# One hybrid diffusion step: final norm's moments on ScalarE, filling products among the first modulation tiles, level masks loaded later

## The edit

- The final norm's moments: VectorE combines all three tiles first and then writes the three results. ScalarE sums each row (`Identity` with an accumulated output), makes the negative mean, sums the squares about it and takes the root, for each tile (`end_moments`). Its large outputs go to a part of `fy` that is read no more.
- Modulation: the turn of a tile comes right behind the tile, not behind the next tile's matmuls. Ahead of the third tile stand 8 filling products (`keep_running`) and ahead of the fourth 5, on data that is there; behind the fourth tile's turn there are 4 in place of 6.
- The level masks (128 x 1536 float32) are issued by GpSimd behind the small inputs, which wait for the third modulation tile, and no longer ahead of them; VectorE's conversion of them moves into `front`.
- ScalarE, not GpSimd, waits for the outputs at the end.

```diff
@@ gpsimd
-            pool.wait_ge(par_in, 16 * (N_PAR_DMAS - N_PAR2))
-            pool.dma_start(level, a["level"]).then_inc(level_in, 16)
             pool.wait_ge(mod_mm, 3)
...
                 if l == 0:
                     for part in range(SMALL_PARTS):
                         small_inputs(0, part)
+                    pool.wait_ge(head_mm, DEPTH)
+                    pool.dma_start(level, a["level"]).then_inc(level_in, 16)
...
-            pool.wait_ge(v_out, 16 * DEPTH)
-            pool.wait_ge(k_out, 16 * DEPTH)
-            pool.wait_ge(s_out, 32 * DEPTH)
-            pool.wait_ge(y_out_s, 16 * NT)
@@ tensor
-                    for i in range(MOD_FIRST + 1):
-                        if i < MOD_FIRST:
-                            mod_rows(0, i, bank[0])
-                        if i >= 1:
-                            mod_turn(0, i - 1, 0, bank[1])
+                    for i in range(MOD_FIRST):
+                        keep_running(bank[0], (0, 0, 8, 5)[i])
+                        mod_rows(0, i, bank[0])
+                        mod_turn(0, i, 0, bank[1])
...
                     pe.wait_ge(modt_cp, MOD_FIRST)
-                    keep_running(bank[0], 6)
+                    keep_running(bank[0], 4)
@@ scalar
+            def end_moments(t):
+                away = fy[:, 2 * t, :]
+                act.wait_ge(end_h, t + 1)
+                act.activation(away, h[:, t, :], ACT.Identity, accum_out=norm_in[:, t, 0, 0:1]).then_inc(end_sum, 1)
+                act.wait_ge(end_sum, t + 1)
+                act.activation(norm_mv[:, t, 0:1], norm_in[:, t, 0, 0:1], ACT.Copy, scale=-1.0 / D).then_inc(end_mean, 1)
+                act.wait_ge(end_mean, t + 1)
+                act.activation(away, h[:, t, :], ACT.Square, bias=norm_mv[:, t, 0:1],
+                               accum_out=norm_in[:, t, 0, 1:2]).then_inc(end_sq, 1)
+                act.wait_ge(end_sq, t + 1)
+                act.activation(norm_rs[:, t:t + 1], norm_in[:, t, 0, 1:2], ACT.Sqrt, bias=eps[:, 2:3],
+                               scale=1.0 / D).then_inc(ln_rt, 1)
...
-                    if t > 0:
+                    if t > 0 and l + 1 < DEPTH:
                         deviation(k, t - 1)
-                        if l + 1 < DEPTH:
-                            modulated(k, t - 1)
-                deviation(k, NT - 1)
+                        modulated(k, t - 1)
+                    if t > 0 and l + 1 == DEPTH:
+                        end_moments(t - 1)
                 if l + 1 < DEPTH:
+                    deviation(k, NT - 1)
                     modulated(k, NT - 1)
+                else:
+                    end_moments(NT - 1)
             for t in range(NT):
                 act.wait_ge(y_up_s, t + 1)
                 dst = y_prompt[0] if t == 0 else y_sample[0, (t - 1) * P:t * P]
                 act.dma_start(dst, h[:, t, :]).then_inc(y_out_s, 16)
+            act.wait_ge(v_out, 16 * DEPTH)
...
+            act.wait_ge(y_out_s, 16 * NT)
@@ vector
-            dve.wait_ge(level_in, 16)
-            link(dve.tensor_copy(lev[:, :, :, :].rearrange("p a b n -> p (a b n)"), level))
...
             def result_rows(k, t):
                 dve.wait_ge(n2_in, 32 * DEPTH)
-                dve.wait_ge(mv_up, NT * (k - 1) + t + 1)
-                link(stt(h[:, t, :], h[:, t, :], norm_mv[:, t, 0:1], rows_end[:, 0, :], ALU.subtract, ALU.mult))
+                dve.wait_ge(end_sq, t + 1)
+                link(stt(h[:, t, :], h[:, t, :], norm_mv[:, t, 0:1], rows_end[:, 0, :], ALU.add, ALU.mult))
...
             def front(l):
                 dve.memset(run[:, :, 0:1], 0.0)
+                if l == 0:
+                    dve.wait_ge(level_in, 16)
+                    link(dve.tensor_copy(lev[:, :, :, :].rearrange("p a b n -> p (a b n)"), level))
...
                 for t in range(NT):
                     experts_in(l, t)
-                    moments(k, t)
                     if l + 1 < DEPTH:
+                        moments(k, t)
                         normal_rows(k, t)
                     else:
+                        dve.sem_inc(end_h, 1)
+                if l + 1 == DEPTH:
+                    for t in range(NT):
                         result_rows(k, t)
```

More of the change, by code:

```diff
@@ L453, in build @@
         first_up = sem("first_up")
+        end_h, end_sum, end_mean, end_sq = sem("end_h"), sem("end_sum"), sem("end_mean"), sem("end_sq")
         x_init = sem("x_init")
@@ L2074, in _ @@
                 act.dma_start(dst, h[:, t, :]).then_inc(y_out_s, 16)
+            act.wait_ge(v_out, 16 * DEPTH)
+            act.wait_ge(k_out, 16 * DEPTH)
+            act.wait_ge(s_out, 32 * DEPTH)
+            act.wait_ge(y_out_s, 16 * NT)
         @block.vector
```

## The program it belongs to

```python
def layer_norm(x, g, b):
    mu = jnp.mean(x, -1, keepdims=True)
    var = jnp.mean(jnp.square(x - mu), -1, keepdims=True)
    return (x - mu) * lax.rsqrt(var + LN_EPS) * g + b

def trunk_layer(h, cond, lp, rope, ctx_k, ctx_v, s0):      # DEPTH = 2 of these
    mod = (jax.nn.silu(cond) @ lp['w_mod'] + lp['b_mod'])[:, None, :]   # w_mod: 1024 x 6144
    sh1, sc1, g1, sh2, sc2, g2 = jnp.split(mod, 6, axis=-1)
    u = h * (1.0 + sc1) + sh1
    m, k, v, s_final = mixing_sublayer(u, lp, rope, ctx_k, ctx_v, s0)   # RWKV-7, attention, pooling
    h = layer_norm(ALPHA * h + g1 * m, lp['ln1_g'], lp['ln1_b'])
    u = h * (1.0 + sc2) + sh2
    f = hier_moe(u, lp)                                                 # 16 experts, two per token
    h = layer_norm(ALPHA * h + g2 * f, lp['ln2_g'], lp['ln2_b'])
    return h, k, v, s_final
```

## Where the time went without the edit

| what | before |
|---|---|
| median of three runs | 1124.96 us |
| the profiled execution, its own time | 1128.52 us |
| its span in the profile | 1126.7 us |
| PE busy | 982.9 us (87%) |
| DVE busy | 491.5 us (44%) |
| ACT busy | 322.7 us (29%) |
| POOL busy | 126.4 us (11%) |

### One profiled run, no edit

The page is one execution under the profiler, slowest core; times in us unless marked ns, Lnnn a source line. Parts: engine busy times, 40 slices in busy tenths (PEclk is TensorE's granted clock), DMA queues, the critical chain, the costliest instruction groups (busy, mean ns, idle before and its releaser), DMA issues.

```text
span 1126.7 us, 28565 instructions
## 1 busy us (share of the span) xinstructions
PE 982.9 (87%) x12572; PEld 595.5 (53%) x12572; DVE 491.5 (44%) x1291; ACT 322.7 (29%) x751; POOL 126.4 (11%) x164
## 2 busy tenths in 40 slices
PE   3899998999979999999659999899997989999920
PEld 2866665777744753333157666577774464333300
DVE  0103776355664344331163337645557443434126
ACT  1231116445511321121133311464551132121120
POOL 1200000213000011221100000012300001111110
PEclk9999998999989799999969999899998999999975
DMA  9976645301094739999547765000106375899851
GB/s 353 335 225 232 241 149 231 109 4 49 5 261 150 280 116 325 392 373 367 177 184 233 281 209 190 19 3 4 49 5 198 139 280 173 320 384 376 315 179 56
DMA packets 144568, 224.44 MB, mean 199 GB/s; under 512 B 20700, under 2 KB 98761, under 8 KB 143616
## 3 DMA queue, kind: packets, MB, share of 16 engines
q1 hardware_dynamic: 131712, 185.61, 48.3%
q0 software_dynamic: 10592, 29.64, 7.1%
q10 hardware_dynamic: 2128, 7.21, 1.6%
HBM read 216.73 MB, written 21.14 MB: 211 GB/s over the span
## 4 chain that ended last, share of the span: by engine, by line
PE 40%; DVE 5%; DMA 2%; ACT 2%; issue 2%; DVEq 0%; ACTq 0%; POOLq 0%; SPq 0%
PE bank L1563 7%; PE bank L1300 5%; PE bank L1467 4%; PE bank L1589 4%; PE bank L1307 3%; PE bank L1347 1%; PE bank L1068 1%; PE bank L1058 1%; PE bank L1212 1%; PE bank L1050 1%; DMA region<-y_rows 1%; PE bank L1547 1%; DMA y_rows<-region,row_out 1%; ACT region L1682 1%; PE bank L1115 1%
## 5 line engine op out<-in xcount | busy, mean ns | idle before, releaser
L1682 ACT ACTIVATE region<-bank 128x512 f32<-128x512 f32 (+3 forms) x322 | 156.5, 512 | 212.6 <-PE bank L1589 73.8
L1563 PE MATMUL bank<-region 128*32 128x512 f32 x1152 | 171.3, 600 | 8.2 <-issue 5.6
L1300 PE MATMUL bank<-u,ring 128*128 128x384 f32 x320 | 107.4, 490 | 0.0
L1563 PEld LDWEIGHTS bank<-region 128*32 128x32 f32 x1152 | 48.4, 111 | 111.4 <-issue 111.4
L1467 PE MATMUL bank<-ring,u 128*128 128x512 f32 x192 | 88.0, 615 | 5.9 <-DVE u L2489 5.9
L1589 PE MATMUL bank<-ring,region 128*32 128x512 f32 x768 | 87.3, 595 | 1.4 <-ACT region L1682 1.4
L1300 PEld LDWEIGHTS bank<-u,ring 128*128 128x128 f32 x320 | 59.5, 190 | 40.0 <-issue 2.5
L1750 ACT ACTIVATE region<-bank 128x384 f32<-128x384 f32 x50 | 23.7, 491 | 172.1 <-PE bank L1300 99.2
L1467 PEld LDWEIGHTS bank<-ring,u 128*128 128x128 f32 x192 | 37.4, 198 | 52.2 <-issue 44.9
L2622 DVE TENSOR_TENSOR region<-region,bank 128x256 f32<-128x256 f32 x24 | 10.1, 421 | 123.3 <-ACT region L2014 94.2
L1307 PE MATMUL bank<-ring,u 128*128 128x384 f32 x192 | 63.8, 487 | 0.0
(11 more groups left out here) (322 smaller groups left out, 1559.5 us busy)
## 6 DMA issues: line engine op xcount, KB each, us to landing
ring<-in_w_mod SPq DMA_DIRECT2D x48, 1024.0 KB
region<-in_moe_w SPq DMA_DIRECT2D x48, 1024.0 KB
ring<-in_moe_w SPq DMA_DIRECT2D x48, 1024.0 KB
ring<-in_w_in SPq DMA_DIRECT2D x20, 768.0 KB
region<-y_rows SPq DMA_DIRECT2D x6, 1024.0 KB, 8.8
region<-g_rows POOLq DMA_DIRECT2D x4, 1024.0 KB, 5.2
ring<-in_w_in SPq DMA_DIRECT2D x12, 256.0 KB
ring<-in_w_out SPq DMA_DIRECT2D x4, 768.0 KB
```

Source lines behind the costliest of these rows:

```text
L1300: last = pe.matmul(dst[:, 0:T], w[:, c, tc(m)], u[:, c, :], start=(c == 0), stop=(c == KT - 1))
L1563: last = pe.matmul(bank[p % 2][cols, :], xs[:, p % 2, c, cols], of[(p * P + CTILE * q) // CAP][:, c, :], start=(c == 0), stop=(c == KT - 1))
L1682: return act.activation(dst, src, ACT.Copy)
```

## A guess before measuring

VectorE was taken to bound the end; in the head the DMA engines were full and TensorE waited for modulation tiles. Gains of 4.1 + 0.5 = 4.6 us took 1124.96 to 1120.4 us, range 1116.5 to 1124.0.

## Timing with the edit

Faster: a run takes 1.2% less time than it did.

The changed kernel took 1110.48 us (median of four runs, 1107.9 to 1118.06) and the kernel before, beside it, 1123.16 us (four runs, 1118.77 to 1125.77). The ratio is 0.988, with a 95% interval of 0.984 to 0.9925: faster by 1.2%, where 1120.4 us and 0.4% were predicted. The profiled execution of the changed kernel is its slowest of the four, 1118.06 us with a span of 1116.3 us; against the 1126.7 us before, the two profiles differ by 10.4 us.

A forecast was written before the change was run, and what follows sets the result against it.

The forecast's parts named there:

- who waits for the outputs: At the kernel's end: which engine waits should move nothing, since the last transfer follows the last result as before.
- The final moments: In the end stage: three tiles' moments, 4.9 us, leave VectorE for ScalarE; about 4.1 us gained after a stall.
- The stall: In the end stage: the third tile's scaling comes behind ScalarE's first moments, costing VectorE some 0.6 to 0.9 us.
- The head: Modulation at the start: TensorE paced by its fillers; two products fewer give back 0.96 us, net about 0.5 us.
- the slow third tile: In the head: 3.61 us at granted clock 0.57, against 1.96 for the fourth; filling products should save 1.65 us.
- eight products: In the head, ahead of the third tile: 0.48 us each, 3.8 us together, with the fourth tile starting at 34.9 us.
- the earlier weights: In the head: tiles behind the moved masks land about 2 us earlier, but this gains nothing.
- The later load of the masks: After the head: TensorE has work all the time, so the masks' transfer there should cost nothing.

## Review

### Why the prediction was wrong

**The main cause.** The kernel gained 1.2% (1110.48 against 1123.16 us, ratio 0.9882, interval 0.984 to 0.9925) and not the forecast 0.4%. The larger part comes from which engine waits for the outputs. GpSimd closes its program with a drain of 6.5 us, and before the change it began that drain only when the last output had landed. With the waits on ScalarE it is over long before. Moving the waits alone took the kernel from 1123.66 to 1114.44 us (ratio 0.9928, interval 0.9903 to 0.9953), and the stretch from VectorE's last result to the end fell from 9.7 to 3.1 us. With SyncE waiting the stretch was 3.1 us too; with the waits put back on GpSimd in the otherwise changed kernel it was 10.0 us.

**The step that failed.** The prediction said that who waits for the outputs should move nothing, since the last transfer follows the last result as before. The transfer does; the ending does not. The warning lay in the profile before: VectorE's last operation ended at 1117.05 us, the transfer had landed by 1119.8 us, when GpSimd's wait ended, and the span ran on to 1126.7 us with no engine busy and no DMA. The prediction took that ending as given and priced the move at nothing, without asking what these 6.9 us were. They belonged almost wholly to one engine: GpSimd's drain of 6.52 us.

**The final moments: right.** The forecast was 4.1 us: three tiles' moments of 1.63 us off VectorE, less a stall of 0.6 to 0.9 us for the third tile's scaling behind ScalarE's first moments. VectorE's stretch fell from 24.7 to 20.2 us, 4.5 us, and the change of the moments alone gave a ratio of 0.9962 (0.9939 to 0.9984, about 4.3 us). ScalarE took 3.0 us a tile (1096.82 to 1099.80 us), as estimated. The stall was over-priced: VectorE waited 0.19 us for that scaling, and 0.57 us in three short gaps together.

**The head: sized from one execution.** The forecast was 0.5 us. It took the slow third tile of the profile before as given, counted on filling products to save 1.65 us on it, and let TensorE's own products set the pace. In the changed kernel's profile that tile did take 1.95 us in place of 3.61. The granted clock of the stretch from 29 to 33 us was 1.00, the upper of its two levels, in place of 0.57, mostly the lower one. By the Trainium skill ("TensorE: Matmul & The Clock Gate", Part 1) the engine has two clock states, idle at 1.2 GHz and busy at 2.4 GHz; the trace agrees, with 3.79 us idle ahead of the slow tile, and the tile's time nearly halved once the products kept TensorE at work. But eight products took 3.62 us, not 3.8, and they began at 25.14 us, some 0.8 us earlier than forecast, so the fourth tile started at 33.5 us and not at 34.9. And the earlier weights were not without use, as the prediction had it: in the changed kernel's profile the first projection waited 1.60 us for its own weights, so their landing set its start.

Which tile runs slowly differs from one execution to the next, and the forecast did not allow for it. Four executions with the old head were profiled, one of them of the kernel before and three with only the end changed. The first projection started at 40.73, 41.10, 44.57 and 44.20 us; in the last two the fourth tile took 3.64 and 3.53 us. In four profiles with the new head it started at 40.01, 39.07, 38.95 and 39.62 us, and neither the third nor the fourth tile took more than 1.96 us. The means are 3.2 us apart, over few profiles. With the head's change alone the kernel's time did not differ clearly from that before (ratio 0.9991, 0.9967 to 1.0014: from 3.7 us faster to 1.6 us slower). So the forecast for the first projection's start was too small, and what of it reaches the end of the kernel stays open.

**The later load of the masks: right as far as the rows show.** It was forecast to cost nothing. The masks' conversion ran at 48.4 us in the changed kernel's profile, and TensorE was busy throughout (16.0 of the 16 us from 41 to 57, and 43.0 of the 43 us from 57 to 100). No kernel with this move alone was measured.

**The range.** It ran from 1116.5 to 1124.0 us, and the median fell 6 us below. From the forecast 1120.4 us to the measured 1110.48 us it is 9.9 us. The ending makes 6.5 of them, a term that was set to zero and for which the range had no room. The moments gave 0.4 us more than forecast, and 1.8 us lie in the starting point: the kernel before was put at 1124.96 us and stands at 1123.16 us with a fourth run. The last 1.2 us are not assigned; the head may hold them, or the scatter of the runs, whose interval is nearly 5 us to each side.

### What to carry to other kernels

Subtract the landing of the last transfer from the end of the span: if several microseconds are left with nothing busy, look up the closing instructions engine by engine. Let an engine that closes quickly wait for the outputs, and let GpSimd run out of work early; here one moved group of waits gave 6.5 us, more than the reworked norm. Before filling products are priced by the clock that they win, look at several executions: in this head the low clock fell on the third tile in some and on the fourth in others, and the start of the first projection moved by 3.8 us between them (40.73 to 44.57 us). Then find what the work behind the products waits for; in the changed kernel's profile it was the next weights.

### What the runs showed of the hardware

GpSimd's closing drain took 6.52 us in the kernel before and in the one with the moments alone, and 6.85 us in three others. It took 7.77 to 8.10 us in the three where it was taken up beside the last scatter; counted from the end of that scatter's issue (1.01 us) it is again 6.5 to 6.9 us. At the start of the program the same engine's drain took 0.19 us. The other engines closed in 8 to 153 ns, but for VectorE, whose 1.32 us cover its last operation. In the Trainium skill, "VectorE: DVE Perf Modes", section "The DRAIN you can't avoid", the boilerplate drains of all five engines are put at a constant 12 ns or so. The trace agrees for TensorE (8 ns), and for ScalarE and SyncE where they waited for the outputs (8 and 13 ns), while GpSimd's is some 500 times that, and here the measurement decides. What GpSimd does in these 6.5 us the traces do not show. Whether they depend on the transfers that GpSimd issued during the program was not tried.
